# Two attention blocks with mixtures of experts: the gate projections as seven block products, the bias masks on VectorE, and one group's down weights loaded earlier into room made by a single row buffer

## The chip, the cores and the metric

The kernel runs on one core of a Trainium2 chip, as one program that holds the whole computation. The metric is the device time of an execution in microseconds (us); the median of the runs counts. TensorE is called PE below, its weight load PEld, VectorE DVE, ScalarE ACT, GpSimd POOL, and SyncE SP (it issues most of the transfers from memory).

## What is computed

Input x is 256 tokens by 1024 numbers, fp32. Two blocks follow each other, each a token mixer and a hierarchical mixture of experts (MoE), with fp32 arithmetic throughout. The first block, cut to what matters here:

```python
hn = rms_norm(x, g_mix)
proj = hn @ w_in
(qa, ka, va, ra, alr, qb, kb, vb, qi, ki, wi, gate_a, gate_b) = jnp.split(proj, ...)
ya = gla_mixer(qa, ka, va, ra, alr, ...) @ w_br_gla
yb = dsa_mixer(qb, kb, vb, qi, ki, wi, rel_bias) @ w_br_att
mixed = jax.nn.sigmoid(gate_a) * ya + jax.nn.sigmoid(gate_b) * yb
x = x + mixed @ w_out
x = x + hier_moe(rms_norm(x, g_ffn), ...)
```

`gate_a` and `gate_b` are 256x1024 each, so the two gates are a product of 256x1024 by 1024x2048. `gla_mixer` is a chunked linear attention: states are built from decayed keys, read by the queries (`o`), normed and multiplied by silu(ra). `dsa_mixer` lets an indexer pick 64 keys per query, adds a bias by relative position, and takes a softmax over them. In `hier_moe` every token picks one of 4 groups and in it 2 of 8 experts; an expert is silu(x w_gate) * (x w_up), times w_down:

```python
for e in range(32):
    hid = silu(xf @ w_gate[e]) * (xf @ w_up[e])
    y = y + combine[:, e:e+1] * (hid @ w_down[e])
```

The experts of the first block are 128 wide (1.5 MB each, 48 MB in all), those of the second 512 wide (6 MB each, 192 MB). The second block's mixer is a forgetting attention beside a dilated attention.

## The kernel before

The kernel is written engine by engine: one block of code for each of SP, POOL, ACT, DVE and PE, in which the order of the code is the order of the engine's work, and counting semaphores between them. Nothing is reordered by a scheduler. So what stands behind a waiting instruction on its engine waits with it.

**Weights.** Six places of 2 MB (`ring`) hold the weights in turn; `load` (L474) waits until PE is done with a place (semaphore `chunk_used`) and issues one transfer. Before the first MoE starts, SP also fills some places in the `arena`, a large area of on-chip memory that is cut by hand into kilobyte columns (`kb(at, n)`), and that many tensors share one after the other. The order in which SP issues the loads is written out (L471 to L545); a load whose place is not yet free holds up the loads behind it.

**Projections of block 1.** The weight `w_in` is taken in chunks of 512 columns (1024x512, 2 MB). The first four chunks already run as seven block products (`seven`, L2676): the 1024x512 weight and the 256x1024 input are cut into 2x2 blocks, DVE forms four sums of weight blocks (`weight_sum`, L1560) and four of x blocks, PE runs seven products where eight would be needed, ACT takes five of the results out of PSUM (L944), and DVE adds the rest (`add_second`, `add_part`, `add_third`, L1600 to L1612). The last four chunks hold the gates. Three of them run plainly in `gate_chunk` (L2751), called three times from the PE code: for each of four blocks of 128 output columns, eight products over the 1024 rows, weights stationary, 256 tokens moving:

```python
for m in range(4):
    for k in range(KD):
        ins = mm(bank(...), w[:, k, m * P:(m + 1) * P], xnT[:, k, :], k == 0, k == KD - 1)
```

All products go through one helper, `mm` (L2088), so most rows of PE have that line; an fp32 product appears in the trace as two passes. ACT applies the sigmoid straight from PSUM (L1121). Around the three chunks PE also runs, for the linear attention, the products with the decayed keys before the first chunk, the outputs `o` between the first and the second, and the transposes of the normed `o` (L2114) between the second and the third. DVE at that time norms the heads of the sparse attention (`group_norm("dsa")`, L1319 to L1323), builds the states (L1850, L1853), norms `o` and multiplies it by silu(ra) (L1863). POOL adds the selection mask to the bias (L761, two instructions over 128x1024 and 128x2048 numbers), which the scaling of the keys on DVE waits for (L1866). After the third chunk come the transposes of the heads, then the fourth gate chunk, spread between the heads of the sparse attention as filling.

**First MoE.** The 32 experts are run as 8 groups of four. A group has 128 slots for tokens, three weights of 2 MB, and this course on PE (`group`, L2484 to L2543): gate product, the columns that say which token sits in which slot (for the group after the next; DVE turns them into integers, L1681), up product, transposes of masks, a part of the scatter of the results of the group before, the transposes of the gathered rows of the next group (`gathered_rows`, L2451), and the down product. The rows of groups 0 and 1 are gathered by PE itself (`gather`); those of the later ones by POOL, with a DMA that picks 128 rows of 4 KB by their token numbers from a copy of the normed x in memory (L776). The gathered rows go to two buffers in turn, `xg_tm[0]` and `xg_tm[1]`, both in the arena. POOL clears both once before the loop (L767, L768).

```python
for half in range(2):
    pool.wait_ge(s_tok, ...)
    pool.wait_ge(s_xd, 32)
    pool.indirect_dma_start(xg_tm[half], None, xs_dram, ...).then_inc(s_row[half], 16)
```

**Second block.** Its mixer follows on PE as soon as the first MoE is through; its MoE streams 192 MB of weights through the same ring and the arena.

Of the kernel before, what the change touches and what calls it, by code (L numbers as in the profile page):

```python
# [27 lines left out]
ALU = mybir.AluOpType  # L28
# [3 lines left out]
P = 128  # L32
# [91 lines left out]
def program(nc, a, out):  # L124

    with ExitStack() as ctx:
# [61 lines left out]
        mix_s = [kb3(at, 4, P) for at in (12, 14, 8, 10)]  # L188
# [9 lines left out]
        a_sum = [[kb3(at + 2 * i, 4, P) for i in range(4)] for at in (50, 82)]  # L198
        q2r = xs[:, 0, :].rearrange("p (t n) -> p t n", t=TT)
# [17 lines left out]
        pick_T = [words(f"picks_T{i}", arena_at + at * 1024, T) for i, at in enumerate((10, 16))]  # L217
        pick, pick_own = kb3(8, TT, P), kb3(9, TT, P)
        picks = [pick, kb3(15, TT, P)]
        pick2 = w_route[0].rearrange("p k n -> p (k n)")[:, 0:TT * P].rearrange("p (t n) -> p t n", t=TT)  # L220
        xg_tm = [kb(18, D), kb(22, D)]
# [6 lines left out]
        silu_g = [[kb(11 + 0.5 * i, P) for i in range(2)],  # L228
                  [const[:, C_COS:C_COS + P], g_dil[:, :, :].rearrange("p i d -> p (i d)")]]
        hid_tm = [kb3(12, 2, P), w_fa[:, :, :].rearrange("p k n -> p (k n)").rearrange("p (i s) -> p i s", i=2)]  # L230
        hid = [kb3(13, EG, P), const[:, C_AFTER:C_AFTER + EG * P].rearrange("p (j s) -> p j s", j=EG)]
# [8 lines left out]
        lg = [kb(at, TT * (LG + NR_COLS + 1)).rearrange("p (t n) -> p t n", t=TT) for at in (20, 8)]  # L240
        sel = [kb(at, TT * NE).rearrange("p (t n) -> p t n", t=TT) for at in (21, 8.5)]
        route_g = [kb(at, TT * 12).rearrange("p (t n) -> p t n", t=TT) for at in (22, 8.75)]
        route_e = [kb(at, TT * 2 * 40).rearrange("p (t i n) -> p t i n", t=TT, i=2) for at in (23, 9)]
        route_m = [kb(at, TT * 2 * 8).rearrange("p (t i n) -> p t i n", t=TT, i=2) for at in (24, 9.75)]
        route_t = [kb(at, TT * NG).rearrange("p (t n) -> p t n", t=TT) for at in (25, 9.875)]
# [53 lines left out]
        s_isum = sem("index_summed")  # L299
# [142 lines left out]

        def turn_value(eng, s, q, per=RING):

            return s if isinstance(q, int) and q == 0 else eng.snap(q * per + s)
# [17 lines left out]
        def _(sp):  # L463
# [44 lines left out]
            sp.wait_ge(s_rel_dram, 16)  # L508
            load_moe1("w_down", w["w_down"][0:EG], FIRST1[2], 0)
# [3 lines left out]
            load_moe1("w_down", w["w_down"][EG:2 * EG], FIRST1[5], 0)  # L513
            sp.wait_ge(s_mix, 8)
# [6 lines left out]
            for g in range(2, 6):  # L521
                for n, name in enumerate(("w_gate", "w_up", "w_down")):
# [9 lines left out]
                    if (g, n) == (3, 0):  # L532
# [4 lines left out]
                        load(AHEAD1[g][n], 0, whole(dst[:, 2:4], src[:, 2:4]))  # L537
# [116 lines left out]
        def product_done(c, p):  # L654

            return 7 * c + PRODUCTS[c].index(p) + 1
# [2326 lines left out]
```

## Time and profile before

| | us |
|---|---|
| median of 3 runs | 915.49 (914.32 to 916.04) |
| span of the profiled execution | 914.7 |
| PE busy | 770.7 (84%) |
| PEld busy | 597.1 (65%) |
| DVE busy | 302.1 (33%) |
| ACT busy | 207.7 (23%) |
| POOL busy | 68.8 (8%) |

The profiled execution has no time of its own beside its span; the span stands for it, 0.8 us below the median of the runs. The span counts from the first to the last instruction of one execution. 310.23 MB are moved in it, 339 GB/s in the mean. Busy shares are means over stages that differ: the first 330 us are the first block, the stretch to about 480 us is the second mixer, and the rest the second MoE.

### The profile page before, as it was taken

The page shows a single profiled execution, that of the slowest core. Times are in us where ns is not written, and L with a number is a line of the kernel's source. Part 1 is how long each engine was busy: PE and PEld are TensorE (multiplying, and loading weights), DVE is VectorE, ACT ScalarE, POOL GpSimd, SP SyncE. Part 2 cuts the span into 40 slices and gives each one's busy share as a digit, 9 for nine tenths or more (in the row PEclk, how much of TensorE's full clock was granted, in tenths as well). Part 3 has the DMA queues.
Part 4 walks back from the last instruction along what each step waited for, and adds up shares of the span by engine and source line. Part 5 has one row for each costly group of instructions (what it writes and reads, how often), then busy time and mean ns, then how long its engine had stood idle before and what let it go on. Part 6 is the DMA issues. An engine that isn't in the chain of part 4 may idle for free.

```text
span 914.7 us, 22062 instructions
## 1 busy us (share of the span) xinstructions
PE 770.7 (84%) x9739; PEld 597.1 (65%) x9739; DVE 302.1 (33%) x752; ACT 207.7 (23%) x441; POOL 68.8 (8%) x76
## 2 busy tenths in 40 slices
PE   7999999999999999999998888767675676856764
PEld 4888888777777678867657666546464454644543
DVE  2676722453444375875343111101010010010101
ACT  2213332321422244436442101001020010100100
POOL 6200020000100030640000000000000000000000
PEclk9999999999999999999999999988898998897987
DMA  9996646357899999452769999999999999999995
GB/s 301 327 355 219 219 165 241 148 200 267 294 408 406 405 357 386 140 231 93 298 254 355 426 427 424 426 426 428 428 428 428 429 428 427 431 428 428 428 428 231
DMA packets 55577, 310.23 MB, mean 339 GB/s; under 512 B 5442, under 2 KB 7194, under 8 KB 43104
## 3 DMA queue, kind: packets, MB, share of 16 engines
q1 hardware_dynamic: 50720, 301.08, 82.6%
q0 software_dynamic: 2912, 4.37, 1.6%
q10 hardware_dynamic: 1888, 3.94, 1.2%
q8 instruction: 46, 0.75, 0.3%
q14 instruction: 11, 0.09, 0.0%
HBM read 307.77 MB, written 4.19 MB: 341 GB/s over the span
## 4 chain that ended last, share of the span: by engine, by line
PE 59%; DMA 34%; DVE 3%; issue 3%; ACT 1%; DVEq 0%; SPq 0%; ACTq 0%
PE ps L2088 56%; DMA ring<-in_w_up 25%; DMA ring<-in_w_down 5%; DMA ring<-in_w_gate 3%; PE ps L2114 1%; PE ps L2261 1%; PE ps L2451 0%; DMA xx<-in_x 0%; ACT y_high_words L1019 0%; DVE arena L1635 0%; PE ps L2128 0%; DVE ring L1577 0%; PE ps L2221 0%; PE ps L2145 0%; PE ps L2498 0%
## 5 line engine op out<-in xcount | busy, mean ns | idle before, releaser
L2088 PE MATMUL ps<-ring,arena 128*32 128x128 f32 (+3 forms) x4944 | 245.9, 319 | 90.2 <-DMA ring<-in_w_gate 43.2
L2088 PEld LDWEIGHTS ps<-ring,arena 128*32 128x32 f32 (+1 forms) x4944 | 191.7, 126 | 139.4 <-DMA ring<-in_w_gate 52.0
L2088 PE MATMUL ps<-arena 32*128 32x256 f32 (+9 forms) x1476 | 129.9, 346 | 2.5 <-issue 1.8
L2088 PEld LDWEIGHTS ps<-arena 32*128 32x128 f32 (+5 forms) x1476 | 97.7, 163 | 29.4 <-issue 21.2
L2088 PE MATMUL ps<-ring,const 128*32 128x256 f32 x864 | 59.9, 421 | 26.9 <-DMA ring<-in_w_down 23.7
L2088 PE MATMUL ps<-ring,xx 128*128 128x256 f32 (+2 forms) x312 | 80.0, 409 | 0.8 <-issue 0.6
L2088 PE MATMUL ps<-xx,ring 128*128 128x256 f32 x352 | 78.8, 382 | 0.0
L2088 PEld LDWEIGHTS ps<-xx,ring 128*128 128x128 f32 x352 | 66.1, 190 | 9.5 <-issue 0.7
L2088 PEld LDWEIGHTS ps<-ring,xx 128*128 128x128 f32 x312 | 58.5, 190 | 15.8 <-issue 6.5
L2088 PEld LDWEIGHTS ps<-ring,const 128*32 128x32 f32 x864 | 28.6, 119 | 53.8 <-issue 37.0
L1647 DVE TENSOR_TENSOR w_fa<-g_dil,ps 128x128 f32<-128x128 f32 x16 | 4.6, 288 | 135.1 <-ACT g_dil L1007 135.1
L1007 ACT ACTIVATE g_dil<-ps 128x128 f32<-128x128 f32 x16 | 4.4, 277 | 191.1 <-PE ps L2088 191.1
L1707 DVE COPY arena<-ps 128x256 f32<-128x256 f32 x32 | 13.6, 425 | 94.7 <-PE ps L2088 94.7
L1647 DVE TENSOR_TENSOR w_fa<-const,ps 128x128 f32<-128x128 f32 x16 | 4.6, 288 | 105.8 <-ACT const L1007 105.8
L1007 ACT ACTIVATE const<-ps 128x128 f32<-128x128 f32 x16 | 4.5, 278 | 135.5 <-PE ps L2088 135.5
L2088 PE MATMUL ps<-ring,xs 128*128 128x512 f32 (+1 forms) x88 | 33.8, 536 | 0.0
L2088 PE MATMUL ps<-w_route,xs 128*128 128x128 f32 x256 | 30.6, 278 | 0.0
L2088 PEld LDWEIGHTS ps<-w_route,xs 128*128 128x128 f32 x256 | 29.3, 192 | 1.2 <-issue 0.5
L1660 DVE TENSOR_TENSOR arena<-ps,gcol 128x512 f32<-128x512 f32 x26 | 17.2, 687 | 34.4 <-PE ps L2088 27.3
L2088 PEld LDWEIGHTS ps<-ring,xs 128*128 128x128 f32 x88 | 16.4, 191 | 14.0 <-issue 13.1
L945 ACT ACTIVATE arena<-ps,stat 128x256 f32<-128x256 f32 x25 | 11.8, 472 | 35.8 <-PE ps L2088 34.7
L2088 PE MATMUL ps<-const,w_route 128*32 128x128 f32 x512 | 15.9, 273 | 2.2 <-issue 2.2
(348 smaller groups left out, 807.3 us busy)
## 6 DMA issues: line engine op xcount, KB each, us to landing
ring<-in_w_up SPq DMA_DIRECT2D x36, 2048.0 KB, 25.1
ring<-in_w_gate SPq DMA_DIRECT2D x35, 2048.0 KB, 23.6
ring<-in_w_down SPq DMA_DIRECT2D x33, 2048.0 KB, 23.9
ring<-in_w_in SPq DMA_DIRECT2D x15, 2048.0 KB, 21.2
arena<-in_w_down SPq DMA_DIRECT2D x5, 2048.0 KB, 8.1
ring<-in_w_out SPq DMA_DIRECT2D x4, 2048.0 KB, 8.9
arena<-in_w_gate SPq DMA_DIRECT2D x4, 2048.0 KB, 12.6
arena<-in_w_up SPq DMA_DIRECT2D x3, 2048.0 KB, 11.2
```

The costliest lines, as they stand in the source:

```text
L945: return act.activation(dst, bank(b, T), ACT.Copy, scale=x_rstd[:, tt:tt + 1])
L1007: act.activation(silu_g[b][j % 2], bank(6, P), ACT.Silu).then_inc(s_silu[b], 1)
L1647: dve.tensor_tensor(hid_tm[1][:, j % 2], silu_g[1][j % 2], bank(7, P), ALU.mult).then_inc(s_h[1], 1)
L1660: dve.tensor_tensor(xg[:, 4 * half:4 * half + 4, :], bank(6 + half).rearrange("p (k s) -> p k s", k=4), gains, ALU.mult).then_inc(s_xg[b], 1)
L1707: dve.tensor_copy(y_exp[:, j % 2], bank(4 + j % 2, T)).then_inc(s_ysb_d[1], 1)
L2088: ins = pe.matmul(dst, w, x, start=start, stop=stop, skip_group_check=True)
L2114: ins = pe.transpose(bank(b0 + m // 2, P, (m % 2) * T + tt * P), src(m, tt), ident)
L2261: ins = pe.transpose(bank(b, P, e * T + j * P), src[w % 2][:, e * T + j * P:e * T + (j + 1) * P], ident)
```

## The change

It has three parts and the moves of tensors that they need.

**Gates.** `gate_chunk` now runs the chunk as seven block products, in the order 1, 2, 6, 5, 7, 3, 4. Each is two blocks of 128 output columns by four blocks of 128 rows, 128 tokens moving, weights (or sums of weights) stationary: 56 products of 128 columns a chunk in place of 32 of 256. DVE gets four sums of weights (128x1024 each), and three adds of results (128x256) a chunk; ACT gets five evictions (128x256) a chunk, two copies of x sums once, and its sigmoids now read on-chip memory and not PSUM. The transposes of `o` stand between products 2 and 6 of the third chunk. On DVE, the norm of the heads stands behind the states and the sums of the second chunk.

**Masks.** The two adds of the mask to the bias stand on DVE, behind the fourth weight sum of the third chunk; POOL has none of them.

**Down weights.** The down weights of experts 1 to 3 of the sixth group (1.5 MB) are loaded to a place of their own, `ahead_down`, when PE has run the fourth product of the branches; the ring's load for this group is expert 0 alone (0.5 MB).

**Room.** The rows gathered for a group have one buffer, half of `xs`; POOL's two clears are gone, and its gather waits also for PE to have transposed the rows before. Buffers of the masks' transposes, of silu(g), of the routing and of the mixer's sums moved to other columns of the arena. SP's load of the first group's down weights waits also for the last gate results, whose sums lay in its place.

```diff
+        ahead_down = kb3(14, EG - 1, D)
...
-        xg_tm = [kb(18, D), kb(22, D)]
+        xg_tm = xs[:, 1, :]
...
             sp.wait_ge(s_rel_dram, 16)
+            sp.wait_ge(s_sev, gates_out(3))
+            sp.wait_ge(s_isum, gates_added(3))
             load_moe1("w_down", w["w_down"][0:EG], FIRST1[2], 0)
...
+            sp.wait_ge(s_br, 4)
+            w5 = w["w_down"][5 * EG:6 * EG].rearrange("e p n -> p e n")
+            sp.dma_start(ahead_down, w5[:, 1:EG]).then_inc(s_extra[-6], 16)
             sp.wait_ge(s_mix, 8)
...
+                    elif (g, n) == (5, 2):
+                        load(AHEAD1[g][n], 0, whole(slot3(AHEAD1[g][n], EG, D)[:, 0:1], w5[:, 0:1]))
...
-                        pool.wait_ge(s_tok, pool.snap(r * NGRP + g * 2 + (half + 1)))
+                        counted_tokens = pool.snap(r * NGRP + g * 2 + (half + 1))
+                        gathered_before = pool.snap(r * (2 * NGRP) + g * 4 + (2 * half + 4))
+                        pool.wait_ge(s_tok, counted_tokens)
+                        pool.sem_inc(s_seen, 1)
+                        pool.wait_ge(s_xgp[0], gathered_before)
...
+                for p in GATE_ORDER:
+                    b, x, w4, start = factors[p]
...
+                    for m in range(2):
+                        for k in range(4):
+                            ins = mm(bank(b, P, m * P), w4[:, k, m * P:(m + 1) * P], x[:, k, :],
+                                     start and m == 0 and k == 0, False)
+                    ins.then_inc(s_prod, 1)
...
-            gate_chunk(CH_GATE + 1)
-            pe.wait_ge(s_gn, 1)
-            transposes(4, lambda m, tt: og[:, tt, m * P:(m + 1) * P], 4, s_gtp, 4)
-            gate_chunk(CH_GATE + 2)
+            gate_chunk(1)
+            gate_chunk(2, {6: gla_transposes})
```

What moved is seen in the order of the instructions. First PE, from the outputs `o` (64x128) over the third gate chunk to the transposes of the heads, before:

```order
L2088 MATMUL ps<-arena 64x128 x15
L2088 MATMUL ps<-xx,ring 128x256 [waits proj_evacuated_by_dve,proj_evacuated_by_act,slot_loaded2]
L2088 MATMUL ps<-xx,ring 128x256 x31
L2114 MATMUL ps<-const,arena 128x128 [waits gla_normed_then_out_block_products_added]
L2114 MATMUL ps<-const,arena 128x128 x7
L2088 MATMUL ps<-xx,ring 128x256 [waits proj_evacuated_by_dve,proj_evacuated_by_act,slot_loaded3]
L2088 MATMUL ps<-xx,ring 128x256 x31
L2114 MATMUL ps<-const,arena 128x128 [waits gla_outputs_out,gla_T,heads_normed]
```

and the same place now, from the third chunk's first product on (`ps` is PSUM, `xx,ring` are x and weights as loaded, `arena` alone are sums of both; a row with waits is the first of its run):

```order
L2227 MATMUL ps<-xx,ring 128x128 [waits index_summed_then_gate_products_added,slot_loaded3]
L2227 MATMUL ps<-xx,ring 128x128 x7
L2227 MATMUL ps<-xx,ring 128x128 [waits products_out_by_act]
L2227 MATMUL ps<-xx,ring 128x128 x7
L2253 MATMUL ps<-const,arena 128x128 [waits gla_normed_then_out_block_products_added]
L2253 MATMUL ps<-const,arena 128x128 x7
L2227 MATMUL ps<-arena 128x128 [waits sums_of_x_quarters,sums_of_weight_quarters,products_out_by_act]
L2227 MATMUL ps<-arena 128x128 x7
```

The transposes of `o`, which stood between two whole chunks, now have the third chunk's first two products ahead of them and five behind, each of which waits for sums of DVE and evictions of ACT.

On DVE, from the last adds of the fourth chunk on, before (L1841 forms the decayed keys; L1319 to L1323 is the norm of the heads; L1850 and L1853 are the states):

```order
L1841 TENSOR_TENSOR arena<-arena 128x512 [waits proj_evacuated_by_dve,gla_decays]
L1319 TENSOR_TENSOR xs<-arena 128x2048 [waits proj_evacuated_by_dve,proj_evacuated_by_act]
L1320 TENSOR_REDUCE stat<-xs 128x32 [waits dve_step]
L1226 TENSOR_SCALAR stat<-stat 128x32 [waits dve_step]
L1229 RECIPROCAL stat<-stat 128x32 [waits means,roots]
L1230 TENSOR_TENSOR stat<-stat 128x32 [waits dve_step]
L1231 SCALAR_TENSOR_TENSOR stat<-stat 128x32 [waits dve_step]
L1232 SCALAR_TENSOR_TENSOR stat<-stat 128x32 [waits dve_step]
L1323 TENSOR_TENSOR arena<-arena,stat 128x2048 [waits dve_step]
L1850 COPY arena<-ps 128x256 [waits gla_decays,gla_updates_then_weights_of_first_slots_in_psum]
L1853 SCALAR_TENSOR_TENSOR arena<-arena,stat,ps 128x128 [waits dve_step] x6
```

and now (L1926 is a sum of weights, L1953 the decayed keys, L1961 and L1964 the states, L1933, L1939 and L1946 the adds of results, L1388 begins the norm of the heads):

```order
L1926 TENSOR_TENSOR ring<-ring 128x4x256
L1961 COPY arena<-ps 128x256 [waits gla_decays,gla_updates_then_weights_of_first_slots_in_psum]
L1964 SCALAR_TENSOR_TENSOR arena<-arena,stat,ps 128x128 [waits dve_step] x6
L1933 TENSOR_TENSOR arena<-ps,arena 128x2x128 [waits seven_products,products_out_by_act]
L1926 TENSOR_TENSOR ring<-ring,arena 128x4x256 [waits seven_products,sums_of_weight_quarters]
L1926 TENSOR_TENSOR arena<-ring 128x1024 [waits seven_products,slot_loaded2]
L1926 TENSOR_TENSOR arena<-ring,arena 128x1024 [waits sums_of_weight_quarters]
L1926 TENSOR_TENSOR ring<-ring 128x4x256
L1939 TENSOR_TENSOR arena<-arena 128x2x128 [waits products_out_by_act]
L1946 TENSOR_TENSOR arena<-ps,arena 128x2x128 [waits seven_products,products_out_by_act]
L1388 TENSOR_TENSOR xs<-arena 128x2048 [waits proj_evacuated_by_dve,proj_evacuated_by_act]
```

The states have moved ahead of the norm, and the sums of two gate chunks stand around them.

On POOL at the loop of the gathers, before:

```order
L767 MEMSET arena 128x1024 [waits rounds_counted]
L768 MEMSET arena 128x1024
L770 UNCONDITIONAL_BRANCH [waits pool_step]
L771 UNCONDITIONAL_BRANCH
L771 ISA
L776 DMA arena<-normed_x_scratch,token 128x1024 [waits slot_tokens,normed_x_in_dram]
```

and now:

```order
L814 ISA [waits slot_tokens]
L817 DMA xs<-normed_x_scratch,token 128x1024 [waits moe_gathered0,normed_x_in_dram]
L812 REGISTER_ALU
L814 REGISTER_ALU [waits slot_tokens]
L817 DMA xs<-normed_x_scratch,token 128x1024 [waits moe_gathered0,normed_x_in_dram]
```

The two clears are gone, both gathers go to the one place in `xs`, and each waits for the rows of the group before (`moe_gathered0`) to have been transposed.

## Rows read from the trace of the kernel before

**Rows 1.** The chain in order of time: start us, us, what.

```profile
73.03 58.05 PE ps L2088 x324
...
881.44 23.96 DMA ring<-in_w_down
```

**Rows 2.** Windows of busy time, by stretch of the span.

```profile
core 0: us, PE busy (x) PEld busy (x) DVE busy (x) ACT busy (x) POOL busy (x), PEclk, DMA share, GB/s
101.90:147.30 45.40, 45.40 (x252) 39.97 (x249) 14.91 (x24) 12.99 (x15) 6.84 (x2) 1.00 0.40 140
190.00:205.00 15.00, 15.00 (x63) 11.74 (x62) 9.36 (x13) 0.00 (x0) 0.00 (x0) 1.00 0.58 219
250.00:298.00 48.00, 46.30 (x842) 35.02 (x840) 19.77 (x51) 12.29 (x24) 4.84 (x5) 1.00 1.03 407
316.60:321.80 5.20, 5.13 (x74) 4.42 (x75) 0.59 (x4) 0.66 (x2) 0.10 (x1) 0.67 1.04 397
586.00:905.00 319.00, 211.58 (x4339) 164.49 (x4332) 35.40 (x86) 27.62 (x57) 0.00 (x0) 0.87 1.00 424
```

**Rows 3.** Timeline of PE, gates: start us, us, engine line op out<-in xcount [idle before].

```profile
101.91 14.08 PE L2088 MATMUL ps<-xx,ring 128*128 128x256 f32 x64
115.92 1.16 PE L2088 MATMUL ps<-arena 64*64 64x128 f32 x32
...
145.61 1.91 PE L2114 MATMUL ps<-const,arena 128*128 128x128 f32 x16
147.35 2.97 PE L2088 MATMUL ps<-xx,ring 128*128 128x256 f32 x13
```

**Rows 4.** PE's narrow passes (timeline), and a group of weight loads (page).

```profile
238.68 3.84 PE L2088 MATMUL ps<-arena,xs 128*128 128x128 f32 x32 [0.64 <-DVE arena L1424]
...
L2088 PEld LDWEIGHTS ps<-xx,ring 128*128 128x128 f32 x352 | 66.1, 190 | 9.5 <-issue 0.7
```

**Rows 5.** Timeline of DVE, ACT and POOL around the gates.

```profile
81.98 1.22 DVE L1577 TENSOR_TENSOR arena<-ring 128x1024 f32<-128x1024 f32 x1 [1.90 <-PE ps L2088]
...
97.48 0.38 ACT L944 ACTIVATE arena<-ps 128x256 f32<-128x256 f32 x1 [3.10 <-PE ps L2088]
...
100.41 2.28 DVE L1319 TENSOR_TENSOR xs<-arena 128x2048 f32<-128x2048 f32 x1
...
108.80 0.42 DVE L1850 COPY arena<-ps 128x256 f32<-128x256 f32 x1
109.25 2.26 DVE L1853 SCALAR_TENSOR_TENSOR arena<-arena,stat,ps 128x128 f32<-128x128 f32 x6
118.24 1.23 DVE L1319 TENSOR_TENSOR xs<-arena 128x1024 f32<-128x1024 f32 x1 [6.72 <-ACT arena L1125]
...
123.56 1.23 DVE L1863 TENSOR_TENSOR arena<-arena 128x1024 f32<-128x1024 f32 x1
```

**Rows 6.** Timeline of PE, first MoE: its second group, then its last.

```profile
256.66 0.58 PE L2088 MATMUL ps<-stat,arena 128*128 128x5 f32 x4 [0.19 <-DVE arena L1424]
...
316.67 0.60 PE L2088 MATMUL ps<-stat,arena 128*128 128x5 f32 x4 [1.53 <-DMA ring<-in_w_up]
...
321.97 1.04 PE L2451 MATMUL ps<-const,arena 128*128 128x128 f32 x8
```

**Rows 7.** Timeline at the row gather, and its landing times (the tile token).

```profile
248.91 3.96 PE L2088 MATMUL ps<-arena,xs 128*128 128x128 f32 x32
...
259.97 0.15 DVE L1681 TENSOR_SCALAR token<-ps 128x1 int32<-128x1 f32 x1
...
260.36 1.03 PE L2451 MATMUL ps<-const,arena 128*128 128x128 f32 x8
...
260.99 1.01 POOL L776 DMA_INDIRECT arena<-normed_x_scratch,token  x1 [10.11 <-DVE token L1681]
...
309.59 1.04 PE L2451 MATMUL ps<-const,arena 128*128 128x128 f32 x8
...
DMA to landing us min/median/max: 6.1/7.7/8.4
```

More of the change, by code:

```diff
@@ L198, in program @@
         a_sum = [[kb3(at + 2 * i, 4, P) for i in range(4)] for at in (50, 82)]
+        gate_t = [kb3(80 + 4 * i, 4, T) for i in range(2)]
+        gate_c22 = [kb3(at, 2, P) for at in (88, 89, 88)]
+        gate_x = [a_sum[0], a_sum[0], [kb3(76, 4, P), kb3(78, 4, P)] + a_sum[0][2:]]
         q2r = xs[:, 0, :].rearrange("p (t n) -> p t n", t=TT)
@@ L909, in square @@
                 def square(tt, c0, c1, stat_col):
[L910 removed]
+                    act.activation((junk2 if m == 1 else xs)[:, tt, c0:c1], x_sb[:, tt, c0:c1], ACT.Square,
                                    accum_out=stat_col).then_inc(s_sq, 1)
@@ new lines, in gate_sigmoid @@
+            def gate_sigmoid(n):
+                gate = (gate_a, gate_b)[n // 2][:, 4 * (n % 2):4 * (n % 2) + 4, :]
+                act.wait_ge(s_sev, gates_out(n + 1))
+                act.wait_ge(s_isum, gates_added(n + 1))
+                act.activation(gate, gate, ACT.Sigmoid).then_inc(s_pev_a, 1)
+            gate_eviction(0, 1)
+            act.wait_ge(s_asum, 4)
+            act.wait_ge(s_rel_dram, 16)
+            for i in range(2):
+                act.activation(gate_x[2][i], gate_x[0][i], ACT.Copy).then_inc(s_asum, 1)
@@ new lines, in _ @@
+            for p in GATE_OUTS[1:]:
+                gate_eviction(0, p)
+            act.wait_ge(s_go, 1)
+            for i in range(2):
+                act.activation(og.rearrange("p t (n i e) -> p t n i e", n=2, i=2)[:, :, :, i],
+                               bank(6 + i).rearrange("p (t n e) -> p t n e", t=TT, n=2),
+                               ACT.Copy).then_inc(s_gog, 1)
+            gate_eviction(1, 1)
+            root(ROOTS["dsa"])
+            gate_sigmoid(0)
+            for p in (6, 5, 7):
+                gate_eviction(1, p)
@@ L1132, in _ @@
+            root(ROOTS["gla"])
+            gate_eviction(1, 4)
+            gate_eviction(2, 1)
+            act.wait_ge(s_gtp, 1)
+            act.activation(gla_T, tiles4(4), ACT.Copy, scale=gcol[:, R_GLA:R_GLA + 1]).then_inc(s_gT, 1)
+            for p in (6, 5, 7):
+                gate_eviction(2, p)
+            gate_sigmoid(1)
+            gate_eviction(2, 4)
+            gate_sigmoid(2)
             act.wait_ge(s_mask, 2)
@@ L2536, in group @@
                     w = slot3(c[2], EG, D)
+                    down = [w[:, j] for j in range(EG)]
+                    if isinstance(n, int) and n == 5:
+                        pe.wait_ge(s_extra[-6], 16)
+                        down[1:] = [ahead_down[:, j] for j in range(EG - 1)]
                     for part in range(2):
```

229 lines of the change are left out of this document (158 added, 71 removed).

## The prediction

> **What bounds the kernel now.** I read the chain in order of time first, then the busy time by stretch, then the timelines of the stretches that the change touches. The chain runs over PE without a break from 73 to 131 us [rows 1], and in the gates' stretch PE is busy in all of its 45.40 us at a granted clock of 1.00, that is at 2.4 GHz, while DVE works 14.91 us of them and the DMA share is 0.40 [rows 2]. So there PE's work is the time, and DVE has room. In the first MoE (250 to 298 us) PE is busy 46.30 of 48.00 us and the DMA share is 1.03 [rows 2]: both are full. The end is another matter: from 586 to 905 us the DMA share is 1.00 and PE works 212 of 319 us, and the chain's last piece of length is a load of down weights [rows 1, 2]. Those weights begin to flow when places come free behind PE's work in the second mixer, so a shift of PE at the end of the first MoE moves the start of that stream and, with it, the end, one to one. I take every gain below as passed on in full.
>
> **Gates: PE.** A chunk is now 64 passes in 14.08 us with its tail; the next work starts 14.01 us after its start [rows 3]. The new chunk has 56 products, 112 passes, of 128 moving columns with 128x128 weights fresh for each. The row nearest to it is the gather of rows in the first MoE: 32 passes of that shape in 3.84 us, of which a tail of about 0.25 is not pitch, so 112 ns each [rows 4]. 112 x 0.112 = 12.54 us, about 1.5 under the 14.0 that a chunk takes up now; I take 1.3, as seven products have six more seams, and 3.9 for three. Everything else there on PE stays: 1.1 for `o`, 1.8 for the heads' 16 transposes and half of that for the 8 of `o` by starts [rows 3].
>
> What speaks against it is the rule that narrow passes are dear. The Trainium skill ("TensorE: Matmul & The Clock Gate", Back-to-back issue gap) gives about 81 ns at 128 columns against 131 at 512 for pairs of weight load and product, so that halving the columns saves little. By a line between the two figures 128 columns cost 0.83 of 256; against our 14.0 / 64 = 218 ns, an estimate, a chunk would take some 20 us and the three would lose about 19 us. The row of 32 passes disagrees, with nearly half the pitch for half the columns.
>
> **Gates: DVE and ACT.** A weight sum over 128x1024 costs 1.22 us, a result add 0.42, an eviction on ACT 0.38, the add taken as the copy of the same size [rows 5]. Three chunks bring DVE 3 x (4 x 1.22 + 3 x 0.42) = 18.4 us, and the masks come on top. 14.9 + 18.4 + 3.5 = 36.8 us in about 42: it fits on the whole, so the question is one place. DVE is free of the fourth chunk's adds at 100.4 [rows 5]. From there: two sums 2.45 (102.9); states 0.42 + 2.26 (105.6); one add and one sum (107.3); the sums of the second chunk wait for its predecessor's fourth product (64 passes, 109.1) and take 3.7 (112.8); two adds (113.6); norm of the heads, 8.4 as it runs now from 100.41 to 108.80 (122.0); add and sum (123.7); norm of `o` and the product with silu(ra), 6.55 from 118.24 to 124.79 (130.3, or 130.8 with the root's table on ACT) [rows 5]; two sums for the third chunk (133.3). PE by then: chunk from 101.91 to 114.45, `o` to 115.53, second chunk to 128.07, two products to 131.65, transposes to 132.5. It stands about 0.8 until 133.3, then does five products, 80 passes, 8.96 (142.3), and the heads' transposes 1.8 (144.1). The fourth gate now starts at 147.35 [rows 3]: 3.2 us earlier. Ends: 3.9 with no stall, about 0 if DVE or ACT are some 3 us later than counted. I take 3.2, because the DVE durations are rows and only the latencies are not.
>
> **Masks.** POOL's two took 6.84 us [rows 2]; on DVE I price them as adds over 128x1024 and 128x2048, 1.23 + 2.28 = 3.5 [rows 5]. They end near 140.5, ahead of the keys, which wait for the heads' transposes at 144: nothing. Without that cover they would cost 3.5. No row speaks for a gain either, as nothing waited for POOL's there.
>
> **Down weights.** The load of 1.5 MB (1.57 MB of 10^6) takes 3.9 us at 407 GB/s [rows 2]. It goes out behind a load issued at about 188 us; from 190 to 205 the DMA share is 0.58 [rows 2], 6.3 free us for 3.9, so it costs nothing. If it pushed later loads back by all of it, PE would still be fed, as the first MoE's next weights are waited for only at 316.67. What it gives: every weight behind the sixth group's lands about 3.9 earlier. In the first MoE only one wait ends with a weight, 1.53 us before the last group's up product [rows 6]; I take 1.4. Behind that stop the granted clock fell, 0.67 in 316.6 to 321.8, a mix of 1.2 and 2.4 GHz [rows 2]; from the slot columns to the rows' transposes the last group took 5.30 (316.67 to 321.97), the second 3.70 (256.66 to 260.36) [rows 6, 7]. If the fall came of the idle time, that is 1.6 more. Together 3.0; ends 0, if DMA is full anyhow and the load moves no landing, and 3.1.
>
> **One row buffer.** Now the token numbers are ready at 260.12, POOL issues 0.87 later and the rows land 6.1 to 8.4 us later, median 7.7, long before PE wants them [rows 7]. With one buffer POOL waits for the transposes as well, behind it on POOL stands only the next gather. So a loop forms: transposes 1.03, handover about 0.06, issue 0.87, landing 7.7, and 0.12 to start, 9.8 us. PE's own period is (309.59 - 260.36) / 5 = 9.85 [rows 7]. It is a tie, and the first round is worse: `xs` is also read by PE's own gather until 252.87, so the first DMA goes at 253.8 instead of 249.8 and its rows are there at 261.6, against 260.36: 1.3 us. Of the five later landings I count two at 0.3 over the period. **+1.9**; ends 0 with landings of 6.1, and 1.9 + 0.05 + 5 x 0.63 = about 5 with 8.4 each time. I take the median, since DMA is as full as before.
>
> The Trainium skill ("DMA: Bandwidth & Descriptors", Anatomy of one DMA) has about 2.0 us plus bytes over 436 GB/s for such a transfer; 0.5 MB would take an estimated 3.2 us and the sum would hold no term for it. The rows have 6.1 to 8.4, at a full DMA, so they decide.
>
> The first group's down weights wait for the last gate sums, near 142.5; SP stands before a free place until about 146 anyway, so nothing. POOL's two clears lay in idle time.
>
> **Sum.** -3.2 - 3.0 + 1.9 = -4.3 on the profiled span of 914.7, 910.4; the median of the runs lies 0.8 above that span, so 911.2 against 915.5. About 0.2%, 1.8 us, is what a measurement of this kernel can tell from no change.
>
> **The rivals.** (B) The gather is hidden after all: landings near 7 us or less make the loop 9.1, under the period, and the first round's lateness is caught up where weights are waited for. For it, the last landing took 6.1; against, the median. -6.2: 909.3. The figure of the Trainium skill's DMA page above would make it this case. (C) DVE comes late: the norm of the heads, placed ahead of the norm of `o`, pushes the transposes and product 6 of the third chunk back by 3 us more, and PE waits away what the gates gave. For it, the chain on DVE has only half a microsecond of idle time from 113 to 133; against, each step is a measured row. What remains is the first MoE's -1.1: 914.4. (D) The round trip of the gather sets the first MoE's period. From 250 us on, each round then costs its landing + 2.1 - 9.85, and the first its landing - 6.45. With 9.2 us, the longest row and a tenth, that is 2.7 + 5 x 1.45 = 10 us, against a gain of 6.2 elsewhere: +3.8, 919.3. It decides from a landing of about 8.6 on. For it, the rows range to 8.4 and DMA will be as full; against, no landing reaches it. (E) Narrow passes are bound by the weight load: its mean row is 190 ns [rows 4], 112 x 0.19 = 21.3 against 14.0 a chunk, +22 in all and near 934; it decides from 14.0 / 112 = 125 ns on, and the row has 112, with loads that overlap. The rule of the Trainium skill's TensorE page above would end on this side as well. (F) The change does not do what it says: the load ahead moves no landing, as a full DMA gives later loads nothing, and the clock falls anyway: -3.2 + 1.9 = -1.3, 914.2.
>
> **Chances.** My forecast and its neighbourhood (909.8 to 913.6) 0.53, B 0.12, C 0.11, F 0.08, D 0.12, E 0.04. Faster by over 0.2% (under 913.7): the forecast, B and the better part of C and F, 0.70. Within 0.2%: the rest of C and F and the mild end of D, 0.18. Slower: most of D, and E, 0.12. The range of 8 in 10 runs from 907.6 (B with no stall on DVE and a little more) to 916.0, which holds C and F and leaves out D's bulk and E.
>
> **What would show it.** Right: a pitch of 108 to 116 ns in the gate products; three chunks and what stands between and behind them, from 101.9 to the fourth gate, in about 42 us; at most 1 us idle ahead of product 6 of the third; no wait for up weights in the last group and a clock of 1.00 there; idle time ahead of the rows' transposes of about 2 us over the first MoE. Wrong: idle PE rows ended by ACT or DVE in each chunk (C), over 5 us ended by the row DMA (D), a pitch over 125 ns (E), a wait for weights as long as before (F), or an earlier end of the first MoE that the end of the program does not follow.

## The result, and the profile after

| | before | changed |
|---|---|---|
| median, us (15 runs each) | 916.01 | 919.64 |
| lowest, highest | 914.21, 924.0 | 916.3, 924.56 |
| span of the profiled execution | 914.7 | 916.7 |

The change made the kernel slower: the ratio is 1.0036, interval 1.0022 to 1.0051, some 3.6 us where 4.3 us of gain were forecast. The time lies above the stated range. Four of the 15 runs of the kernel before lie 5 to 8 us above its median, and no profile of such a run was kept.

Below, the lead is by how much the changed kernel does the same work earlier than the kernel before, each in its one profiled execution. The first half went as forecast. The timeline of PE in the changed kernel, to be laid beside [rows 3]: start us, us, the instruction, in brackets the idle time before it.

```profile
101.88 3.84 PE L2227 MATMUL ps<-xx,ring 128*128 128x128 f32 x32
105.55 3.74 PE L2227 MATMUL ps<-arena 128*128 128x128 f32 x32
...
114.58 1.15 PE L2227 MATMUL ps<-arena 64*64 64x128 f32 x32
115.66 3.84 PE L2227 MATMUL ps<-xx,ring 128*128 128x128 f32 x32
...
131.84 1.04 PE L2253 MATMUL ps<-const,arena 128*128 128x128 f32 x8
133.47 3.81 PE L2227 MATMUL ps<-arena 128*128 128x128 f32 x32 [0.59 <-issue]
...
142.48 1.91 PE L2253 MATMUL ps<-const,arena 128*128 128x128 f32 x16
144.22 3.62 PE L2227 MATMUL ps<-xx,ring 128*128 128x256 f32 x16
```

32 passes of the new shape start 3.67 us before what follows them (101.88 to 105.55), 115 ns each; a chunk takes 12.7 us up to `o`; PE idles once, 0.59 us, ahead of product 6 of the third chunk; the fourth gate starts at 144.22 where it started at 147.35. This gain stands in every profile looked at: from the chunk's first product to the fourth gate it is 42.34 to 42.36 us in five kernels of this document with the new gates, and 45.44 and 45.45 in the kernel before and in `b_pad256`, which has its gates. The windows say the same of the other engines (to [rows 2]):

```profile
core 0: us, PE busy (x) PEld busy (x) DVE busy (x) ACT busy (x) POOL busy (x), PEclk, DMA share, GB/s
101.90:147.30 45.40, 44.81 (x409) 43.95 (x408) 35.33 (x46) 21.67 (x33) 0.00 (x0) 1.00 0.47 165
190.00:205.00 15.00, 15.00 (x56) 10.32 (x55) 7.19 (x15) 0.00 (x0) 0.00 (x0) 1.00 0.83 316
250.00:298.00 48.00, 44.37 (x820) 32.67 (x813) 18.99 (x51) 12.84 (x26) 5.96 (x5) 1.00 1.02 405
316.60:321.80 5.20, 5.20 (x55) 3.27 (x45) 2.21 (x7) 1.38 (x4) 1.56 (x2) 1.00 1.04 384
586.00:905.00 319.00, 213.69 (x4310) 166.95 (x4306) 34.67 (x84) 27.34 (x56) 0.00 (x0) 0.86 1.00 422
```

DVE went from 14.9 to 35.3 us in the gates' stretch, the load ahead raises the DMA share of 190 to 205 us from 0.58 to 0.83, and the granted clock of the last group is 1.00 (also from 308.90 to 318.30, where that group now stands). But from 586 to 905 us the same stream moves 422 GB/s where it moved 424.

The transposes of the gathered rows show the first MoE (to [rows 7]; timeline of PE, then the transfers' landing):

```profile
257.49 1.06 PE L2590 MATMUL ps<-const,xs 128*128 128x128 f32 x8 [0.23 <-DMA xs<-normed_x_scratch,token]
267.78 1.09 PE L2590 MATMUL ps<-const,xs 128*128 128x128 f32 x8 [0.26 <-issue]
...
289.10 1.07 PE L2590 MATMUL ps<-const,xs 128*128 128x128 f32 x8 [0.68 <-DMA xs<-normed_x_scratch,token]
...
308.90 1.06 PE L2590 MATMUL ps<-const,xs 128*128 128x128 f32 x8 [0.27 <-DMA xs<-normed_x_scratch,token]
318.33 1.04 PE L2590 MATMUL ps<-const,xs 128*128 128x128 f32 x8
325.85 2.01 PE L2275 MATMUL ps<-const,xx 128*128 128x128 f32 x16 [0.94 <-DVE xx L1808]
...
DMA to landing us min/median/max: 6.3/7.3/8.6
```

The five periods from 257.49 to 308.90 take 51.41 us where they took 49.23, 2.2 more; the last stretch to the transposes takes 9.43 where it took 12.38 (309.59 to 321.97). The second mixer's first transposes start at 325.85, against 328.95 before: 3.1 us ahead. When PE reaches the second MoE, at 478 us, the lead is 3.6. A lead of two single executions is in part chance: `both_fit`, `both_plain` and `both_stop` below run the same instructions up to the loop, and stand at the first of these transposes at 258.22, 257.46 and 262.21 us. What a part is worth is taken from medians further down.

Then the lead goes. Load for load, by the landings that the trace records, the weights that landed at 511 us in the kernel before land 2.5 us earlier in the changed one; those that landed at 675 us, 2.4 earlier; those at 724, 0.9 earlier; those at 788, 0.9 earlier; those at 842, 2.1 later; and the last, at 905, 2.0 later. So 1.5 us are lost between 675 and 724, and 2.9 between 788 and 842, and almost nothing between. The first 1.1 us, between 478 and 511, are lost while the stream fills; `a_fit` below loses 0.3 there and has it back by 631, so I leave that part open. What stands there is in the transfers by queue. The loop of the second MoE in the changed kernel, one stretch in which the lead goes and then one in which it doesn't (kind of queue, packets, MB, share):

```profile
DMA packets 1630, 23.72 MB, mean 424 GB/s; under 512 B 182, under 2 KB 182, under 8 KB 182
q1 hardware_dynamic: 1621, 23.58, 99.4%
q8 instruction: 9, 0.15, 1.2%
...
DMA packets 1773, 25.71 MB, mean 428 GB/s; under 512 B 204, under 2 KB 204, under 8 KB 204
q1 hardware_dynamic: 1773, 25.71, 100.7%
```

These are 668 to 724 us and 727 to 787. On the queue `instruction` there are nine packets of 16 KB: the program's own code is loaded, in the middle of a loop. I call this a reload. In the loop of the kernel before there are none at all, from 612 to 905 us:

```profile
DMA packets 8528, 124.08 MB, mean 423 GB/s; under 512 B 955, under 2 KB 955, under 8 KB 955
q1 hardware_dynamic: 8528, 124.08, 99.5%
```

and over the whole execution the page counts, before and then after:

```profile
q8 instruction: 46, 0.75, 0.3%
```

```profile
q8 instruction: 65, 1.06, 0.5%
```

At the same place PE stops for 6.26 us for nothing that the profile shows, right behind the loop's branch (timeline of PE, changed kernel):

```profile
669.97 0.19 PE L2227 MATMUL ps<-const 128*1 128x1 f32 x2
676.42 0.79 PE L2227 MATMUL ps<-w_route,xs 128*128 128x128 f32 x2 [6.26 <-issue]
```

The trace's record of that branch lasts 7.4 us, and 7.2 at the second such place (788 us); in the kernel before, each of the loop's branches lasts 0.2. That the code is PE's is read from this and from a count: in the kernel before, PE runs 11740 instructions besides the loop's five repeats, for 46 packets, 255 each. One pass of the loop is 1620 instructions of PE from branch to branch, by this between six and seven packets; why nine are loaded is not shown. The three products of gates as seven brought 72 products (288 instructions) and 10 waits more: the loop's code begins 298 instructions, 256 + 42, later than before.

### The profile page after: what moved, and what is told of

The parts are those of the page before. It is cut to its first block, busy times and chain, and to the rows that moved or that the text cites. A ratio compares the mean times of both kernels' runs of the same rounds, so it can differ in the third digit from the quotient of the medians.

```text
span 916.7 us, 22431 instructions
## 1 busy us (share of the span) xinstructions
PE 772.3 (84%) x9883; PEld 602.5 (66%) x9883; DVE 321.8 (35%) x775; ACT 214.5 (23%) x458; POOL 63.9 (7%) x72
## 4 chain that ended last, share of the span: by engine, by line
PE 60%; DMA 32%; issue 5%; DVE 1%; ACT 1%; DVEq 0%; POOLq 0%; SPq 0%; ACTq 0%
PE ps L2227 57%; DMA ring<-in_w_up 13%; DMA ring<-in_w_down 8%; DMA ring<-in_w_gate 8%; DMA xs<-normed_x_scratch,token 3%; PE ps L2590 1%; PE ps L2253 1%; PE ps L2400 1%; DMA xx<-in_x 0%; PE ps L2267 0%; ACT y_high_words L1060 0%; PE ps L2360 0%; PE ps L2284 0%; PE ps L2275 0%; DVE arena L1493 0%
## 5 line engine op out<-in xcount | busy, mean ns | idle before, releaser
L2227 PE MATMUL ps<-ring,arena 128*32 128x128 f32 (+2 forms) x4816 | 224.5, 308 | 74.3 <-DMA ring<-in_w_up 31.7
L2227 PEld LDWEIGHTS ps<-ring,arena 128*32 128x32 f32 (+1 forms) x4816 | 182.9, 125 | 115.0 <-DMA ring<-in_w_gate 37.2
L2227 PE MATMUL ps<-arena 32*128 32x256 f32 (+9 forms) x1556 | 144.1, 346 | 9.9 <-issue 9.1
L2227 PEld LDWEIGHTS ps<-arena 32*128 32x128 f32 (+5 forms) x1556 | 111.5, 169 | 37.4 <-issue 28.7
L2227 PE MATMUL ps<-xx,ring 128*128 128x256 f32 (+1 forms) x304 | 53.8, 332 | 0.0
L2227 PEld LDWEIGHTS ps<-xx,ring 128*128 128x128 f32 x304 | 46.2, 191 | 4.8 <-issue 0.7
L2227 PE MATMUL ps<-w_route,xs 128*128 128x128 f32 x256 | 35.0, 300 | 13.3 <-issue 13.3
L2227 PEld LDWEIGHTS ps<-w_route,xs 128*128 128x128 f32 x256 | 33.2, 212 | 15.0 <-issue 14.3
L2227 PE MATMUL ps<-arena,ring 128*128 128x128 f32 (+1 forms) x160 | 27.2, 320 | 0.0
L817 POOL DMA_INDIRECT xs<-normed_x_scratch,token x8 | 9.6, 1200 | 221.3 <-PE ps L2227 160.0
```

The source lines that it names most:

```text
L817: pool.indirect_dma_start(xg_tm, None, xs_dram, bass.IndirectOffsetOnAxis(token[:, half:half + 1], 0), bounds_check=T - 1, oob_is_err=Fals ...
L2227: ins = pe.matmul(dst, w, x, start=start, stop=stop, skip_group_check=True)
```

## The experiments

**Theory 1** came of these rows: the loop's code stands at another place against the blocks of 256 instructions, no longer stays loaded from pass to pass, and each reload sets the stream of weights back. **Theory 2**: the lead melts in a full stream for another reason (the gather, the clock, the state in which the stream starts), and the packets are a sign of nothing. The kernels below were timed in three batches, each beside the kernel before, whose median lay at 915.66, 915.71 and 915.87. The changed kernel was not timed again in them: where its 919.64 is compared, 916.01 is the kernel before beside it.

### The place of the loop's code

`b_pad42`: the kernel before, moved by 42 instructions of PE.

```diff
             pe.sem_inc(s_used, RING)
+            for _ in range(42):
+                pe.sem_inc(s_seen, 1)
             norm(0)
```

> The kernel before, with 42 instructions of PE that do nothing (increments of an unused count) ahead of its first work, where PE waits for x anyway. The change put 298 instructions of PE ahead of the loop of the second MoE, and 298 is 256 + 42: the loop's code then stands against blocks of 256 instructions just as in the changed kernel. Theory 1 (code loading): the loop's code is loaded again in every other pass, some 18 instruction packets of 16 KB more, two stops of about 7 us of PE at the loop's branch, and the time rises by 2 to 4.5 us, to 918 to 920.5. Theory 2 (the lead melts in the full weight stream for other reasons, such as the gather or the clock): 916.0, as before, and no more packets.

Measured: 925.55 (920.37 to 930.8), ratio 1.0106, 1.007 to 1.0141. 64 packets in place of 46, 18 of them in the loop, and PE stops behind the branch:

```profile
7.54 3.65 PE L2128 MATMUL ps<-const,xx 128*128 128x128 f32 x16 [7.54 <-issue]
...
679.62 6.36 PE L2088 MATMUL ps<-w_route,xs 128*128 128x128 f32 x32 [6.60 <-issue]
```

The first row shows a fault of the experiment: the increments take 0.15 us each, more than PE's wait for x covers, and the first product starts 2.6 us late. In the profiled execution only 0.5 us of that is left when the loop begins; in the loop 5.4 us are lost. The kernel before, with not one product changed, shows the reloads. Its time lies 5 us above what was expected: the profiled execution, the second fastest of the six, ends 5.9 us late, and what the slower ones lost beyond that no trace shows.

`a_pad20`: the changed kernel, 20 at the same place (`range(20)`).

> The changed kernel with 20 such instructions of PE at its start: the loop's code stands 62 past the place of before in its block. A control for added instructions as such. Theory 1: if the place in the block decides, 42 and 62 are of one kind (the stretch in which the loop's 1620 instructions need a block more is 83 long), so the reloads stay and the time is that of the changed kernel, 919.6. Theory 2: 919.6 too.

Measured: 922.05, ratio 1.006 (1.0035 to 1.0084), 74 packets, three reloads in the profiled execution. The place 62 is as bad as 42. The time is 2.4 above the changed kernel's in the first batch, with intervals that overlap.

`a_pad96`: 56 at the start and 5 ahead of each of eight waits for weights in the group ahead of the loop.

```diff
                         for i in range(2):
+                            if isinstance(n, int) and n == 1:
+                                for _ in range(5):
+                                    pe.sem_inc(s_seen, 1)
                             arrived(c[3 * j + i], q, 2)
```

> The changed kernel with 96 such instructions ahead of the loop (56 at the start, 40 in eight places of the second MoE where PE waits for weights): the loop's code stands 138 past the place of before. Theory 1: out of the stretch of 83, so no reloads, no stops at the branch; the lead of 2.4 us that the changed kernel still has at the loop's second pass stays to the end: 913.6, at most 915.2. Theory 2: 919.6, the padding does nothing.

Measured: 920.25, not 914. The reloads are gone (47 packets, branches of 0.2 us, and the stream keeps its place from 631 us to the end to 0.1 us). But the padding cost more than it gave: PE's first product starts at 9.68 us, not at 4.9, and the first MoE ends 6.8 us later than in the changed kernel. The expectation failed by the experiment's own cost, so it was made again in another way, as was `gates_only`, with the same padding and, of the changes, only gates and masks.

> The changed kernel with gates and masks as changed, but the row buffer double again (with its clears) and no down weights loaded ahead, padded to the same place as the last one (138). Theory 1: the gates give 3.1 us at the first MoE's start, and nothing takes them back but what the start of the weight stream costs: 912.9 to 914. Theory 2, with the gather as the cause: 912.9, while the single-buffer kernel of this batch stays at 919.6; with another cause in the stream: 916 to 919.

Measured: 918.35, no reloads, with the same late start; 1.9 below `a_pad96`.

`a_fit`: the changed kernel, moved by 24 products of one column just ahead of the loop, where weights are waited for.

```diff
-                release()
+                for _ in range(1 if b == 0 else 25):
+                    release()
                 with pe.Fori(0, rounds) as r:
```

> The changed kernel with 24 one-column products of PE (96 instructions) more, just ahead of the loop of the second MoE, where the stream of weights sets the time and PE has idle time; the stage before is left as it is. The loop's code stands 138 past the place of before. Theory 1 (code loading): no reloads in the loop, and the lead stays: 912.5 to 915.2. Theory 2 (the lead melts in the stream anyway): 917 to 920.

Measured: **915.29** (913.36 to 919.44), ratio to before 0.9996, 0.9984 to 1.0009. 47 packets, none in the loop:

```profile
DMA packets 8303, 120.79 MB, mean 419 GB/s; under 512 B 931, under 2 KB 931, under 8 KB 931
q1 hardware_dynamic: 8303, 120.79, 98.5%
```

In its profile the lead is 3.1 us at 631 us and 3.2 at the end. So 24 products that compute nothing take back what the reloads had cost: the changed kernel lay 3.63 us above the kernel before beside it, `a_fit` lies 0.42 below, 4.05 in all. Theory 1 holds, and the expected range just does not: the time is 0.1 above its upper end.

`b_pad256`: the kernel before with 64 such products, a whole block of 256 instructions.

> The kernel before with 64 one-column products of PE (256 instructions) just ahead of the loop: the loop's code moves by a whole block and keeps its place in it. A control for added instructions. Theory 1 (the place in the block decides): no reloads, 915.7 as before. If the length of the code ahead of the loop, or the added work itself, were the cause: reloads, 918 and more.

Measured: 915.82, ratio 0.9996 (0.9979 to 1.0013), 47 packets, none in the loop. Neither added products nor a longer program is the cause.

### What of the change is worth what

`gates_fit`: gates and masks alone, with the two row buffers and the whole load in the ring as before, and the 24 products.

```diff
-        xg_tm = xs[:, 1, :]
+        xg_tm = [kb(18, D), kb(22, D)]
...
-            sp.wait_ge(s_br, 4)
-            w5 = w["w_down"][5 * EG:6 * EG].rearrange("e p n -> p e n")
-            sp.dma_start(ahead_down, w5[:, 1:EG]).then_inc(s_extra[-6], 16)
...
-                        pool.wait_ge(s_xgp[0], gathered_before)
```

> Gates and masks as changed, row buffer double again with its clears, no down weights loaded ahead, and the same 24 products. Theory 1: the first MoE ends 3.1 us earlier than before and the time is 912.9, up to 1.5 more if the start of the stream costs some. If the single row buffer cost 2.4 and the load ahead gave 2.95, as the trace of the changed kernel reads, this kernel lies 0.5 above a_fit. Theory 2: 916 to 919.

Measured: **912.60** (911.4 to 914.18), ratio 0.996, 0.9946 to 0.9974. It does not lie 0.5 above `a_fit` but 2.7 below. The last group shows why, with nothing loaded ahead:

```profile
306.77 1.04 PE L2584 MATMUL ps<-const,arena 128*128 128x128 f32 x8
312.92 0.60 PE L2221 MATMUL ps<-stat,arena 128*128 128x5 f32 x4 [0.58 <-DMA ring<-in_w_up]
316.65 1.04 PE L2584 MATMUL ps<-const,arena 128*128 128x128 f32 x8
323.64 2.01 PE L2269 MATMUL ps<-const,xx 128*128 128x128 f32 x16 [0.41 <-DVE xx L1802]
```

The wait for the up weights is 0.58 where it was 1.53, the granted clock stays at 1.00, and the stretch takes 9.88 us where it took 12.38: without the load, most of what was to be the load's gain is there. The gates did not bring it either. `b_pad256` and `b_pad42` run the first MoE of the kernel before with its gates; their last group, first `b_pad256`, then `b_pad42` (the window's last three numbers are granted clock, DMA share and GB/s):

```profile
312.69 1.04 PE L2451 MATMUL ps<-const,arena 128*128 128x128 f32 x8
318.87 0.60 PE L2088 MATMUL ps<-stat,arena 128*128 128x5 f32 x4 [0.63 <-DMA ring<-in_w_up]
322.61 1.04 PE L2451 MATMUL ps<-const,arena 128*128 128x128 f32 x8
312.70:322.60 9.90, 9.27 (x169) 6.93 (x168) 4.00 (x11) 2.14 (x5) 0.98 (x1) 1.00 1.03 402
```

```profile
319.45 0.60 PE L2088 MATMUL ps<-stat,arena 128*128 128x5 f32 x4 [1.33 <-DMA ring<-in_w_up]
312.60:323.20 10.60, 9.27 (x170) 6.93 (x169) 4.00 (x11) 2.14 (x5) 0.99 (x1) 1.00 1.03 400
```

The wait is 0.63 and 1.33 us, the clock 1.00 both times, and the stretch takes 9.92 and 10.61 us. The fall of the clock, and a good part of the 12.38, belonged to the one profiled execution of the kernel before; why it came there stays open.

`a_noahead_fit`: as `a_fit`, single row buffer, but the sixth group's down weights whole in the ring (the three lines of the load taken out, as above).

> The changed kernel with the single row buffer, the sixth group's down weights whole in the ring again, none ahead, and the same 24 products. It tells the load ahead's worth: 2.95 us above a_fit at the last group of the first MoE if the stop for the up weights and the fall of the clock come back (theory of the prediction); the same as a_fit if the fall of the clock is a matter of chance and the slower groups hide the wait (rival).

Measured: 915.40, ratio 0.9993 (0.9975 to 1.0011), against 915.29 with the load: no difference that can be measured. In its profile no weight is waited for in the last group, and the clock does not fall (1.00 from 316 to 322 us); that the groups are late enough by the gather for this is the likely reason.

`both_fit`: two row buffers again, one in `xs` and one where the third expert's weights stood, and two experts ahead.

```diff
-        ahead_down = kb3(14, EG - 1, D)
+        ahead_down = kb3(14, 2, D)
...
-        xg_tm = xs[:, 1, :]
+        xg_tm = [kb(22, D), xs[:, 1, :]]
...
-            sp.dma_start(ahead_down, w5[:, 1:EG]).then_inc(s_extra[-6], 16)
+            sp.dma_start(ahead_down, w5[:, 2:EG]).then_inc(s_extra[-6], 16)
```

> The changed kernel with two row buffers (half of xs, and 4 KB a partition where the third of the down weights loaded ahead stood), two experts' down weights ahead in place of three, and the same 24 products. If the single buffer costs 2.4 us, this one keeps the load's gain and loses that cost: 2 us under a_fit, 911 to 913. If the gather is hidden in a_fit as well, the same as a_fit.

Measured: **912.25** (911.36 to 912.99), ratio 0.9952, 0.9939 to 0.9965: 3.5 us faster than the kernel before beside it, and so some 7.1 faster than the changed kernel (3.46 + 3.63). Two pairs that differ by the row buffers price it alike: 915.29 - 912.25 = 3.0 with a load ahead, 915.40 - 912.60 = 2.8 without. The load itself is worth 912.60 - 912.25 = 0.35 with two buffers and 0.1 with one, neither told from nothing by these runs.

### What of a reload costs

`both_stop`: `both_fit` with 48 increments at the head of every pass of the loop.

```diff
                     fresh = isinstance(n, int) and n == 0
+                    if not isinstance(n, int):
+                        for _ in range(48):
+                            pe.sem_inc(s_seen, 1)
```

> The kernel both_fit with 48 increments of an unused count by PE at the head of each pass of the second MoE's loop (0.15 us each in the trace of b_pad42, so about 7 us), which is a stop of PE at the place and of the length of those in the changed kernel, in six passes in place of two, with no code loaded. It tells what of a reload costs. If PE's stop costs (each cost about 2.2 us in the changed kernel): some 13 us more, 925. If the packets of code cost, by the time they take of the transfers' engines: 912.3 as both_fit, at most 914.

Measured: 913.27 (911.51 to 918.15). PE stops at the loop's head for as long as in a reload,

```profile
680.48 5.29 PE L2225 MATMUL ps<-w_route,xs 128*128 128x128 f32 x32 [6.43 <-issue]
```

and in the loop's repeats the weights land as if nothing had been: against `a_fit`, a kernel with no stops, the difference goes from 4.60 to 4.75 us from 628 to 892 us. There a stop of PE costs the stream next to nothing, since a load is issued some 25 us before it lands. In the repeats it is not the stop that sets the weights back but the loading.

The difference of 4.60 is there before the repeats. The profiled execution is the slowest of the eight (918.15): it ends the first MoE 3.9 us behind that of `both_fit`, which runs the same code up to there, and the loop's first pass, in which code is loaded in every kernel, costs it more:

```profile
570.69 5.56 PE L2225 MATMUL ps<-w_route,xs 128*128 128x128 f32 x32 [7.30 <-issue]
575.00:580.00 5.00, 5.00 (x128) 4.55 (x130) 0.69 (x1) 1.93 (x4) 0.00 (x0) 1.00 0.48 203
```

Around this stop SP issues no load from 561.80 to 579.61 us, the DMA share falls to 0.48, and the stream is set back 2.4 us. So a stop can cost as well, where the queue runs empty; in the changed kernel's two reloads it does not: the DMA share of no 4 us falls below 0.98 there. The median lies 1.0 us above that of `both_fit` (913.27 against 912.25, 8 and 6 runs whose ranges overlap).

`both_plain`: `both_fit` without its 24 products (`release()` once).

> The kernel both_fit without its 24 added products: the loop's code stands 42 past the place of before, as in the changed kernel. Theory 1: the reloads come back, 64 or 65 packets, two or three stops of some 7 us at the branch, and the time rises by 4 to 5 us over both_fit, to 916.3 to 917.3. Theory 2 (the 24 products help in another way): 912.3 without reloads.

Measured: 916.88, 4.6 above `both_fit`, as expected (4.5 with each against the kernel before beside it); but the runs go from 910.16 to 923.58, wider than those of any other kernel here. In the profiled execution, one of the fastest, the loop's code was loaded again once only (9 packets), with a stop of 6.36 us at 731.70, and its lead over the kernel before fell from 5.95 to 3.2 us by 788 us. The reloads come in one, two or three of the passes.

## Why the prediction was wrong

- **Gates.** Forecast 3.2 us, seen 3.13 (147.35 to 144.22); pitch 115 ns for 112, idle time 0.59 for 0.8. The kernel with gates and masks alone is 3.1 us under the one before. Right. The Trainium skill ("TensorE: Matmul & The Clock Gate", Back-to-back issue gap) gives about 81 ns at 128 columns and 131 at 512; by these figures the chunk would have grown, and these fp32 passes do not follow them: 115 ns at 128 columns against 218 at 256.
- **Masks.** Nothing waits for them: on DVE they ran from 136.56 to 139.98, the keys were scaled at 144.50. Right. They were not tried alone.
- **One row buffer.** Forecast 1.9 within 0 and 5; the profile has 2.2 in five periods, 0.3 at the first, and 0.5 at the end, the runs 2.8 to 3.0. The mechanism was right, PE does wait for the rows (0.23, 0.26, 0.68 and 0.27 us ahead of the transposes, 1.4 in all), and the size was a third short. The rows did not land later than forecast (median 7.3 for 7.7), so the term was not missed by the landing: about 1 us of the rounds' 2.5 is no wait for rows and stays open, and the 0.5 at the end of the first MoE was in no term.
- **Down weights.** Forecast 3.0, measured 0.1 to 0.35. This is the term that was most mis-sized. I priced the load by one wait and one fall of the clock in a single execution, as if both stood in every execution. In `b_pad256` and `b_pad42`, with the old gates and no load ahead, the wait was 0.63 and 1.33 and the clock did not fall. Of the 2.95 us that the last group got shorter, 2.5 come with nothing loaded ahead in `gates_fit`, and 2.5 with nothing changed there at all in `b_pad256`. That the profile after shows nearly the 3.0 of the forecast was luck of the execution it is compared with.
- **"I take every gain below as passed on in full."** This is the step that turned the sign. The lead reached the stream of weights (3.1 at 326 us, 3.6 at 478), and the reloads of PE's code took it back and more: 4.05 us by `a_fit`, 4.5 by `both_plain` against `both_fit`, 4.4 in the profile from 675 us to the end. No rival named it; the last sign of being wrong, an earlier end of the first MoE that the end of the program does not follow, named the symptom without a cause or a price. The time of rival D, 919.3, lies close to the measured one by chance: D needs landings of 9.2 us, and the rows landed after 6.3 to 8.6, with 1.4 us of waiting for them. What the trace of before could have told: a loop of PE's that runs without one packet of code, and a change that puts some 300 instructions ahead of it.

By medians the parts make: gates -3.1, one buffer +2.8 to 3.0, the load -0.1 to -0.35, reloads +4.05. That this sums to the 3.6 measured is no check, as the reloads' 4.05 is the remainder; the check is the 4.5 and the 4.4 above. Without the reloads the forecast of 4.3 us would still have been missed: `a_fit` is 0.4 under the kernel before, for the load's gain is not there and the buffer's cost is.

The Trainium skill ("Runtime: NRT & Kernel Launch", Instruction fetch mechanics) says that PE's instruction memory holds 2048 instructions, is refilled in blocks of 256, and that a taken branch to code outside the current window of blocks waits for a transfer. The trace agrees in the block (255 instructions a packet) and in the wait (7.4 us at the branch in a full stream). By that figure a loop of 1620 instructions would fit, and shifts of 0, 138 and 256 instructions did keep it loaded; 42 and 62 did not. That the number of blocks which the loop touches decides fits these five, but was not shown. Which places are bad in general, and why the reload comes in some passes and not in others, stays open.

## What to carry to other kernels

Code ahead of a loop is not free for the loop: when a change adds instructions to an engine, compare the packets on the instruction queue inside later loops, before and after, and try the change again with a few idle instructions ahead of the loop before judging it. A wait, or a fall of the clock, that one execution shows at the end of a stage is not a sum that a change can collect: look first whether a second execution of the same code shows it. And room that is made for a transfer by giving up a double buffer has to be paid from what the transfer brings: here 3 us for at most 0.35.

## What the runs showed of the hardware

- Code loading takes its time from a full stream of weights far beyond its bytes: 9 packets of 16 KB are 0.15 MB, an estimated 0.35 us at 424 GB/s, and the weights fell back by 1.5 and 2.9 us. The packets take 1.0 to 2.2 us each, by the share above (1.2% of 56 us) 0.67 us of all 16 transfer engines. The trace records each load's landing in 16 parts, and PE waits for the last. From the load that landed at 673.0 us in the changed kernel to the last one, the eight parts that land first kept their lead to 0.2 us, the other eight lost 3.3 to 4.5, and the time from a load's first part to its last grew from 4.8 to 9.3 us. It grew in the other three kernels with reloads too (`b_pad42` 4.5 to 10.0, `both_plain` 4.4 to 7.3, `a_pad20` 4.3 to 11.1 behind its second reload), and not in `a_fit` (4.9 throughout) or `b_pad256` (5.5 to 5.6). So a reload holds up some of the parts, and a load counts from its slowest. The trace does not name the engines; that the packets stand in the queue of these eight was not shown.
- A small instruction of DVE can last as long as a clearing by POOL beside it. In the single-buffer kernels POOL's work behind the gathers comes later and meets the end of the first MoE. Timeline of DVE and POOL, changed kernel:

```profile
322.04 1.84 POOL L825 MEMSET arena<- 128x2048 f32 x1
...
323.46 2.22 DVE L1799 TENSOR_SCALAR posm<-posm 128x80 f32<-128x80 f32 x1
323.78 1.84 POOL L826 MEMSET arena<- 128x2048 f32 x1
324.48 1.29 DVE L1808 COPY xx<-ps 128x512 f32<-128x512 f32 x2
```

The 2.22 us end with the second clearing (325.62); the same instruction took 0.34 in the kernel before, where it started 0.28 us ahead of the end of a clearing, and 0.82 in `gates_fit`, where it started 0.76 ahead. In all three it ends 0.06 us behind the clearing. The copies behind it are what PE's last wait of the stage (0.94 us, above) ended with. No run moved the clearings, so this is read from the rows alone.
